# Hybrid encoder layer: rows of keys and values turned in steps 4 to 11 of the gate and attention program, first index keys loaded one program earlier

## The diff under test

`turn_rows` runs in steps 0, 4, 5, 6, 7, 8, 9, 10 and 11 in place of 0, 1, 3, 4, 6, 7, 9, 10 and 12. Block 0 of the index keys comes from `ik_first`, a tile of its own behind `kv_first`, which the projection program loads with one more transfer. The wait for the whole `ikT` stands with those for `kT` and `vT`, ahead of block 1. `INDEX_AT`, at which the samples' index scores begin, goes from 15 to 14 with the last row step, and in a step that has both, ScalarE runs the gate's tanh ahead of the samples' index keys.

```diff
@@ project_in
-        q_first, kv_first = keep["q"], keep["kv_first"]
+        q_first, kv_first, ik_first = keep["q"], keep["kv_first"], keep["ik_first"]
...
                 sp.dma_start(kv_first[:], zt[K0:IQ0, 0:P].rearrange("(h d) t -> d h t", d=HD)).then_inc(next_in, 16)
+                sp.dma_start(ik_first[0:IDX_DIM], zt[IK0:IW0, 0:P]).then_inc(next_in, 16)
...
-            sp.wait_ge(next_in, 16 * 3)
+            sp.wait_ge(next_in, 16 * 4)
@@ gate_and_attend
-    ROW_STEP = [3 * t // 2 for t in range(NT)]
+    ROW_STEP = [0] + list(range(4, NT + 3))
     INDEX_AT = ROW_STEP[-1] + 3
...
-                if cached_at(n) is not None:
-                    index_keys(cached_at(n))
                 for U in range(GLU):
                     if ends[U] + 1 == n:
                         glu_tanh(U)
+                if cached_at(n) is not None:
+                    index_keys(cached_at(n))
...
             def turn_rows(t):
                 cols = slice(t * P, t * P + P)
-                if t == 0:
+                if t == 1:
                     pe.wait_ge(ik_in, 16)
-                if t == 1:
                     pe.wait_ge(k_in, 16)
                     pe.wait_ge(vT_in, 16)
                 if t:
                     pe.wait_ge(v_ok, 2 * t)
                     pe.wait_ge(k_ok, t)
-                TR(ps_l[0][:, 512:512 + IDX_DIM], ikT[:, cols], ident[0:IDX_DIM, 0:IDX_DIM])
+                TR(ps_l[0][:, 512:512 + IDX_DIM], ikT[:, cols] if t else ik_first[0:IDX_DIM], ident[0:IDX_DIM, 0:IDX_DIM])
...
+            keep["ik_first"] = nc.alloc_sbuf_tensor_at("ik_first", [P, P], F32, offset=keep["back_base"] + 17408 + 8 * KV_HEADS * P)
```

More of the change, by code:

```diff
@@ L1589, in gate_and_attend @@
         v_nat, v_last = sb("v_nat", [P, TILES, W]), sb("v_last", [P, W])
-        q, kv_first = keep["q"], keep["kv_first"]
+        q, kv_first, ik_first = keep["q"], keep["kv_first"], keep["ik_first"]
         iq = nc.alloc_sbuf_tensor_at("iq_s", [P, DEC_B, HP * DEC_S], F32, offset=keep["back_base"] + 17408)
```

## What the kernel has to compute

```
h = RMSNorm_pre(x) * (1 + scale) + shift          # 1024 prompt tokens + 8 x 16 sample tokens
q, k, v, iq, ik, iw, za, u, zs = split(h @ w_in)  # attention, its indexer, its gate; state space, its gate
attn  = attend(q, k, v over the top 256 keys by the indexer's scores) * silu(za)
y_ssm = gelu(s5(u)); y_ssm *= sigmoid(y_ssm @ w_glu + b_glu); y_ssm *= silu(zs)
y = x + gate * RMSNorm_post(concat(attn, y_ssm) @ w_out)
# k, v and ik are also outputs, with a token in each row
```

## Baseline

| | before |
|---|---|
| median time | 2302.9 us |
| profiled execution | 2313.74 us, span 2311.9 us |
| PE busy in the span | 2137.5 us, 92% |
| DVE, ACT busy | 1253.8 us (54%), 719.3 us (31%) |
| DMA, mean | 125 GB/s |

### Profiler output for the unedited kernel

One profiled execution on the slowest core, in us unless ns is written; L12 is line 12 of the kernel. 1 busy time (PEld: TensorE's weight loads), 2 busy tenths in 40 slices (PEclk: granted clock), 3 DMA queues, 4 the chain that ended last, 5 costly groups with the idle time before them and its releaser, 6 DMA issues. The chain is left out here.

```text
span 2311.9 us, 33438 instructions
## 1 busy us (share of the span) xinstructions
PE 2137.5 (92%) x12705; PEld 1886.4 (82%) x12705; DVE 1253.8 (54%) x2489; ACT 719.3 (31%) x1407; POOL 311.2 (13%) x588
## 2 busy tenths in 40 slices
PE   6898898999999999999999997799898899998996
PEld 4578887888899999999999996678786678875784
DVE  5455645444423888887777663667663352123224
ACT  5331122111133333333332211545453242221331
POOL 0254343455400000000000000000000200004001
PEclk9899899999999999999999998899998599999997
DMA  9863356655543333333333433734421222227335
GB/s 350 319 172 88 113 131 143 169 175 170 155 111 81 91 91 96 87 95 97 92 104 95 100 91 123 193 109 144 110 87 45 80 73 74 77 78 218 97 94 178
DMA packets 375899, 288.66 MB, mean 125 GB/s; under 512 B 124809, under 2 KB 317521, under 8 KB 374457
## 3 DMA queue, kind: packets, MB, share of 16 engines
q1 hardware_dynamic: 350050, 249.62, 39.4%
q10 hardware_dynamic: 24368, 33.18, 4.3%
q0 software_dynamic: 1328, 3.80, 0.5%
HBM read 226.32 MB, written 60.20 MB: 124 GB/s over the span
## 5 line engine op out<-in xcount | busy, mean ns | idle before, releaser
L1293 PE MATMUL ps_z<-h_hi,w_hi 128*128 128x384 f32 (+2 forms) x1936 | 666.7, 344 | 0.0
L1295 PE MATMUL ps_z<-h_hi,w_lo 128*128 128x384 f32 (+2 forms) x1936 | 657.1, 339 | 0.0
L1294 PE MATMUL ps_z<-h_lo,w_hi 128*128 128x384 f32 (+2 forms) x1936 | 656.9, 339 | 0.0
L1293 PEld LDWEIGHTS ps_z<-h_hi,w_hi 128*128 128x128 f32 (+1 forms) x1936 | 363.4, 188 | 15.9 <-issue 5.6
L1294 PEld LDWEIGHTS ps_z<-h_lo,w_hi 128*128 128x128 f32 (+1 forms) x1936 | 363.4, 188 | 5.0
L1295 PEld LDWEIGHTS ps_z<-h_hi,w_lo 128*128 128x128 f32 (+1 forms) x1936 | 362.9, 187 | 5.3
L877 DVE TENSOR_TENSOR w_lo<-w_raw,w_hi 128x512 fp32r<-128x512 f32 (+1 forms) x172 | 123.2, 717 | 354.7 <-ACT w_hi L543 353.1
L2663 DVE TENSOR_TENSOR o_lo<-o_raw,o_hi 128x512 fp32r<-128x512 f32 x128 | 90.3, 706 | 283.8 <-ACT o_hi L2619 283.7
L543 ACT ACTIVATE w_hi<-w_raw 128x512 fp32r<-128x512 f32 (+1 forms) x172 | 107.5, 627 | 259.7 <-DMA w_raw<-in_w_in 200.6
L2619 ACT ACTIVATE o_hi<-o_raw 128x512 fp32r<-128x512 f32 x128 | 81.1, 634 | 312.1 <-PE ps_out L2804 241.1
L1009 DVE MAX8 top<-score 128x8 f32<-128x1024 f32 (+5 forms) x192 | 171.1, 891 | 3.4
(11 more groups left out here) (436 smaller groups left out, 3169.0 us busy)
## 6 DMA issues: line engine op xcount, KB each, us to landing
w_raw<-in_w_in SPq DMA_DIRECT2D x176, 256.0 KB, 3.1
wada<-in_w_ada SPq DMA_DIRECT2D x32, 1024.0 KB, 9.1
o_raw<-in_w_out SPq DMA_DIRECT2D x128, 256.0 KB, 3.0
wg<-in_w_ada SPq DMA_DIRECT2D x32, 512.0 KB, 4.9
zt<-z_sb ACTq DMA_DIRECT2D x28, 576.0 KB, 4.3
g_raw<-in_w_glu SPq DMA_DIRECT2D x24, 512.0 KB, 4.3
xs<-in_x_prompt SPq DMA_DIRECT2D x8, 1024.0 KB, 6.9
iq_raw<-zt SPq DMA_DIRECT2D x48, 128.0 KB, 3.3
```

Source lines behind the costliest of these rows:

```text
L1293: M(to, w_hi[q][:, k, 0:m], h_hi[:, kk, cols], start=kk == 0, stop=False)
L1294: M(to, w_hi[q][:, k, 0:m], h_lo[:, kk, cols], start=False, stop=False)
L1295: return M(to, w_lo[q][:, k, 0:m], h_hi[:, kk, cols], start=False, stop=kk == KB - 1)
```

## Expected

TensorE was taken as the bound after the loads at the start. 8.5 us gained, less 1.4 for turns and 1.5 for stores, made 5.6 us faster: 2297.3 us, range 2292.5 to 2302.0.

## Measured

The kernel needs nearly the same time, 0.38% more.

The changed kernel takes 2309.65 us (median of 6, 2307.58 to 2313.75), the kernel before on the same chip 2301.8 us (median of 6): ratio 1.0038, 95% interval 1.0026 to 1.005. It is slower by some 8 us, and the forecast was 5.6 us faster.

The account below looks back on a forecast made before the run.

Parts of the forecast that it names:

- the extra load and the order of index keys are worth nothing: At the program's start and in the index work: the extra 32 KB load and the order of index keys bring 0 us.
- the 2.9 us in the sum: Given back from the start's gain: 1.4 us for turns in steps with gate matmuls and 1.5 us for stores.
- The split of v_raw was forecast 8.5 us earlier: Step 5: with only two blocks ahead of it, the split could start at about 1445.5 instead of 1454.2 us.
- 1.4 for one more turn beside gate matmuls: Row steps: six turns instead of five lie in steps with gate matmuls, giving back about 1.4 us.
- 1.5 for stores that have less time to land: Rows every step: the store of block t-2 has one step less before its buffer is rewritten; 1.5 us allowed.
- The claim that what the start gains reaches the end: After the first 60 us of the gate and attention program TensorE is the bound nearly without a gap, keeping the start's gain.
- The way named for a slower end: Six row steps from 6 on each wait 2.5 us for their store, 15 in all: about 2311 us; slower had chance 0.06.

## Looking back

### Why the prediction was wrong

**The main cause.** The change moved the end of the row steps from step 12 to 11, and the samples' index work hangs on that: it started one step earlier. With that, ScalarE's copies of index keys, which wait for a transpose on TensorE, came to stand ahead of the split of gate weights in steps 13, 15, 17, 25 and 27, instead of in 20 and 22. VectorE waits for that split before it normalises the probabilities, and TensorE for the probabilities: 10.8 us of waits in steps 13 to 27 in place of 3.7. With the index work put one step back, and all else as changed, the kernel took 2298.9 us instead of 2309.65; with that step (and the new place of the gate's tanh) put into the kernel before, with its old rows, it took 2313.8 us instead of 2301.1; and with the index work left early but its copies placed behind the split, 2296.7 us. The last also shows that it is the order on ScalarE.

**The step that failed** is the sentence that the extra load and the order of index keys are worth nothing. It gave no term and no reason for `INDEX_AT`, whose line the diff doesn't touch, but which is computed from the row steps and goes from 15 to 14 with them, as the description of the change says. That step cost the changed kernel 10.8 us (2309.65 against 2298.9 with it put back), and the kernel before 12.7 us. A second step was mis-sized: with the index work put back, the change is level with the kernel before (ratio 0.9993, 0.9983 to 1.0003) and not 5.6 us faster, since more of the gain at the start was given back than the 2.9 us in the sum.

**What was right.** TensorE no longer waits for ikT or vT; steps 0 to 3 run while these land. The split of v_raw was forecast 8.5 us earlier and came 7.8 us earlier, counted from the program's first load (17.95 against 25.77 us), with v_raw's first half there in time.

**What was right in kind and wrong in size.** The forecast gave back 2.9 us of that lead: 1.4 for one more turn beside gate matmuls, 1.5 for stores that have less time to land. With the index work out of the way, the lead over the kernel before was 8.0 us at the start of the split of v_raw (17.8 against 25.8 us from the program's first load) and 0.1 us when VectorE began the softmax of the unit of step 13: nearly all of it went back. Counted from the softmax of step 5's unit, where the lead was 9.6 us, TensorE was idle for 3.2 us more than before in that stretch and busy for 6.2 us more. The busy time was not in the sum beyond the one turn: the mean granted clock was 0.76 there in place of 0.81, by an estimate from the rows worth up to 3.9 us. One wait that was not on the list was taken away by a run: the load of za for the next query tile was queued behind index rows and cached keys, the steps now reached its reader sooner than it landed, and ScalarE stood 5.29 us for it. With that load issued earlier 4.5 us of the lead were still there at step 13, at a mean clock of 0.81; but TensorE's idle time fell by only 0.8 us, and the time was not clearly better (2298.1 against 2298.9 us). The rest is not taken apart by a run.

**The claim that what the start gains reaches the end**, since TensorE is the bound from there, failed between steps 5 and 13, where TensorE waited for ScalarE and VectorE and worked at a lower mean clock. From step 34 on it held: the changed kernel's lag of 5.8 us there stayed within 1.7 us to step 63, and in the kernel with the index work one step back the lead of 1.4 us stayed as it was.

**The way named for a slower end**, waits for the store of a block in each of six row steps, 2.5 us each, was not what happened: the changed kernel has two such waits on ScalarE, 1.80 us in step 10 and 0.36 us in step 11. The first was passed on: TensorE's wait for probabilities in step 10 was 3.0 us, against 1.1 us before. That is near the 1.5 us that the forecast allowed for stores. The time came out slower for another reason, and the price that was right by chance (2311 us) is no support for it.

**What stays open.** From the program's first load to the end of the span the changed kernel's trace is 2.2 us longer than before's (885.7 against 883.5), while the timed runs differ by 7.85 us. At step 63 the lag in the trace is 4.2 us; 2 us of it are made up behind that, in work that the change doesn't touch (553.0 against 555.0 us). The traces are single executions in which clock drops fall in different places; the stretch from step 13 to 34 alone, 6.9 us longer (113.3 against 106.4), comes nearer to the timed difference. Which drops a timed run has is not seen. How much the changed start is worth by itself is open too: with the index work put back the kernel is not clearly faster than the one before (ratio 0.9983 to 1.0003), and with za loaded early as well it is, by a little (0.9972 to 0.9996).

### What to carry to other kernels

When a schedule constant moves, look for what is computed from it: here the phase of a two-step rhythm against another rhythm decided the result, not the work moved on purpose. On an engine that works in order, a short copy that waits for TensorE belongs behind work whose inputs are there already and for which others wait. And when a stretch is made faster, list the loads whose readers it now reaches sooner, in the order of their queue; here the one that was moved took a wait away, but no time clear of the noise.

### What the runs showed of the hardware

A wait of a few microseconds can be followed by some microseconds at half clock. In the changed kernel TensorE was busy for 0.05 us of the 3.9 us ahead of 1548.4 us, at a granted clock of 1.00; from 1549.7 us on the granted clock was at half (1.2 of 2.4 GHz) while TensorE was busy throughout, and then full again. The windows:

```profile
1544.50:1548.40 3.90, 0.05 (x1) 0.00 (x0) 3.87 (x7) 2.21 (x4) 0.00 (x0) 1.00 0.02 5
1549.70:1553.10 3.40, 3.40 (x8) 1.66 (x8) 1.93 (x7) 2.14 (x6) 0.00 (x0) 0.51 0.00 0
1553.10:1560.00 6.90, 6.90 (x38) 5.34 (x37) 0.96 (x2) 1.54 (x5) 0.00 (x0) 1.00 0.28 78
```

By an estimate from these rows, half of the 3.4 us, 1.7 us, is what the clock cost. The drop doesn't follow from the wait's length alone: the wait of 1.85 us in step 13 was followed by 6.7 us at half clock in the kernel before with early index work (by the same estimate 3.4 us lost), while the wait of 1.86 us in the same step of the changed kernel was followed by none. The Trainium skill's page "TensorE: Matmul & The Clock Gate", Part 1, states that the lower rate is the default and that activity releases it; the rows agree in so far as these drops came behind idle stretches and ended in busy ones.
